# Experts' tokens and outputs through row tables in DRAM, with the next job's token transposes between the last down products

## The edit

Two tables of rows in DRAM, `x_rows` and `y_rows`, hold 128 rows of 4 KB for each job. After routing, each token's two row numbers are computed, and GpSimd writes the 256 tokens to their rows by four indirect DMAs. For each job GpSimd loads 128 rows as they lie, TensorE transposes them (8 transposes, placed between the two halves of the next to last down product) and ScalarE and VectorE split them. The job's output goes unweighted to `y_rows`; after all jobs four indirect DMAs fetch two rows for each token, and these are weighted, added, normed by rows, transposed and added to the residual. The selection matrices, the weight transposes, the scatter matmuls and the accumulator go. The first unit of a job no longer runs ahead. HHI and HLO have two buffers instead of one; the last two modulation tiles come after the router. `x_rows`, and the part of `y_rows` for the extra jobs, are zeroed earlier in the kernel. The dense SwiGLU uses the new order of its last units too.

```diff
+            def turn_tokens(j):
+                pe.wait_ge(xn_full, 16 * j + 16)
+                for c in range(C):
+                    last = nc.tensor.transpose(PS[6 + c // 4][:, P * (c % 4):P * (c % 4) + P], XN[:, P * c:P * c + P],
+                                               IDENT)
+                last.then_inc(xt_psum, 1)
+
-            def swiglu(phase, base, j, groups, between):
+            def swiglu(phase, base, j, groups):
+                if phase == "exp":
+                    pe.wait_ge(xhi_ready, j + 1)
+                    pe.wait_ge(x_split, j + 1)
                 for s in range(NS):
-                    if phase == "exp" and s == 1:
-                        pe.wait_ge(selT_sbuf, j + 1)
                     for n in range(4):
-                        if phase == "ffn" or s or n:
-                            gate_up(phase, base, j, s, n, groups)
+                        gate_up(phase, base, j, s, n, groups)
                         if n == 1 and s:
                             turn_hidden(base, s - 1, groups)
-                    if s:
-                        down(phase, base, j, s - 1, groups)
-                turn_hidden(base, NS - 1, groups)
-                between()
-                down(phase, base, j, NS - 1, groups)
+                    if phase == "exp" and s == 1:
+                        pe.wait_ge(down_free, j + 1)
+                    for f in range(2):
+                        if s:
+                            down(phase, base, j, s - 1, f, groups)
+                        if s == NS - 1 and f == 0:
+                            turn_hidden(base, s, groups)
+                            if phase == "exp":
+                                turn_tokens(j + 1)
+                for f in range(2):
+                    down(phase, base, j, NS - 1, f, groups)
...
             pe.wait_ge(mod_ready, 5)
-            modulation(1, 10, MOD_TILES)
...
-            def job(j):
-                swiglu("exp", NS * j + NS, j, 1, lambda: gather(j + 1))
-                turn_weights(j + 1)
-                first_unit(j + 1)
-                pe.wait_ge(ey_sbuf, j + 1)
-                for b in range(4):
-                    for half in range(2):
-                        c = 2 * b + half
-                        last = mm(PS[(6, 7, 1, 3)[b]][:, TT * half:TT * half + TT], YNAT[:, 0, P * c:P * c + P],
-                                  SELWT, start=True, stop=True)
-                    last.then_inc(scat_psum, 1)
-
+            pe.wait_ge(down_free, 1)
+            modulation(1, 10, MOD_TILES)
             pe.wait_ge(mod_ready, 6)
-            gather(0)
-            turn_weights(0)
-            first_unit(0)
+            turn_tokens(0)
             with pe.Fori(0, NE) as j:
-                job(j)
+                swiglu("exp", NS * j + NS, j, 1)
...
-            norm_sum(8)
+            turn_outputs(1)
...
             def job(j):                                             # ScalarE
                 fn(WARM[:, 1:2], WARM[:, 0:1], ACT.Silu)
-                hidden = swiglu("exp", NS * j + NS, j, 1)
-                hidden(NS - 1)
-                split("exp", 2 * FFN_LOADS, j)
-                gathered(j + 1)
-                split("exp", 2 * FFN_LOADS + 1, j)
+                swiglu("exp", NS * j + NS, j, 1)
+                tokens_high(j + 1)
+                for u in range(AHEAD):
+                    split("exp", 2 * FFN_LOADS + u, j)
                 act.wait_ge(lo_used, 2 * FFN_LOADS * (j + 1) + UNITS["exp"])
+                act.wait_ge(y_free, 16 * j + 32)
                 for half in range(2):
-                    last = fn(YNAT[:, 0, 512 * half:512 * half + 512], PS[4 + half], ACT.Copy)
-                last.then_inc(ey_sbuf, 1)
+                    last = fn(YB[:, 512 * half:512 * half + 512], PS[4 + half], ACT.Copy)
+                last.then_inc(down_free, 1)
...
+            for g in range(G):
+                act.wait_ge(pick_full[2 * g], 16)
+                fn(PICK[g][:, 0], PICK[g][:, 0], ACT.Copy, scale=SHARE[:, g, 0:1]).then_inc(pick_act, 1)
...
+            def tokens_in(j):                                       # GpSimd
+                src = x_jobs[j] if isinstance(j, int) else x_jobs[bass.ds(j, 1)].rearrange("a s d -> (a s) d")
+                pool.dma_start(XN, src).then_inc(xn_full, 16)
+
+            def job(j):
+                pool.wait_ge(xt_psum, j + 1)
+                tokens_in(j + 1)
+                pool.wait_ge(down_free, j + 2)
+                pool.dma_start(y_jobs[bass.ds(j, 1)].rearrange("a s d -> (a s) d"), YB).then_inc(y_free, 16)
+
+            pool.wait_ge(y_free, 32)
+            pool.wait_ge(hn_sbuf, 4)
+            pool.wait_ge(rows_ready, 1)
+            for g in range(G):
+                for k in range(2):
+                    nc.gpsimd.indirect_dma_start(x_rows, bass.IndirectOffsetOnAxis(ROWI[:, g, k:k + 1], 0), HN[:, g],
+                                                 None).then_inc(rows_in, 16)
+            pool.wait_ge(rows_in, 16 * 2 * G)
+            tokens_in(0)
...
+            pool.wait_ge(y_free, 16 * over + 16 * (NE + 2))
...
+            for g in range(G):
+                for k in range(2):
+                    nc.gpsimd.indirect_dma_start(PICK[g][:, k], None, y_rows,
+                                                 bass.IndirectOffsetOnAxis(ROWI[:, g, k:k + 1], 0))\
+                        .then_inc(pick_full[2 * g + k], 16)
...
+            def tokens_low(j):                                      # VectorE
+                dve.wait_ge(xhi_ready, j + 1)
                 for b in range(2):
-                    last = nc.vector.tensor_copy(XLO[:, 4 * b:4 * b + 4, 0:SLOTS],
-                                                 PS[6 + b].rearrange("p (c s) -> p c s", c=4))
+                    last = tt(XLO[:, 4 * b:4 * b + 4, 0:SLOTS], PS[6 + b].rearrange("p (c s) -> p c s", c=4),
+                              XHI[:, 4 * b:4 * b + 4, 0:SLOTS].bitcast(F32), ALU.subtract)
                 last.then_inc(x_split, 1)
```

More of the change, by code:

```diff
@@ L346, in build @@
                                                       sem("att_sbuf"))
[L347 to L354, removed]
+        hn_psum, hn_sbuf, logit_psum, second_ready, second_exp = (
+            sem("hn_psum"), sem("hn_sbuf"), sem("logit_psum"), sem("second_ready"), sem("second_exp"))
+        chosen, place_psum, jobs_ready, rows_ready = (sem("chosen"), sem("place_psum"), sem("jobs_ready"),
+                                                      sem("rows_ready"))
+        zero_ready, rows_in, xn_full, xt_psum = sem("zero_ready"), sem("rows_in"), sem("xn_full"), sem("xt_psum")
+        down_free, y_free, pick_full = (sem("down_free"), sem("y_free"),
+                                        [sem(f"pick_full{i}") for i in range(2 * G)])
+        pick_act, pick_dve = sem("pick_act"), sem("pick_dve")
+        y_out = sem("y_out")
+        dve_order, act_order, pool_order = sem("dve_order"), sem("act_order"), sem("pool_order")
         gram_psum, gram_sbuf = sem("gram_psum"), sem("gram_sbuf")
@@ L921, in swiglu, with down, by, run @@
-            def swiglu(phase, base, j, groups, between):
+            def down(phase, base, j, s, f, groups):
+                if f == 0:
+                    pe.wait_ge(hhi_ready, base + s + 1)
+                    pe.wait_ge(hlo_ready, base + s + 1)
+                def by(parts):
+                    def run(w):
+                        for g in range(groups):
+                            for half in range(2):
+                                for i, h in enumerate(parts):
+                                    last = mm(PS[4 + 2 * g + half], h[:, s % 2, f, T * g:T * g + T],
+                                              w[:, 512 * half:512 * half + 512],
+                                              start=(s == 0 and f == 0 and i == 0 and len(parts) == 2),
+                                              stop=(s == NS - 1 and f == 1 and len(parts) == 1))
+                        return last
+                    return run
+                unit(phase, down_unit(s, f), j, by((HHI, HLO)), by((HHI,)))
@@ new lines, in turn_outputs @@
+            def turn_outputs(time):
+                for c in range(C):
+                    for g in range(G):
+                        if c % 4 == 0:
+                            pe.wait_ge(yn_dve if g else yn_act, 2 * time + c // 4 + 1)
+                        last = nc.tensor.transpose(PS[YT_BANKS[c // 2]][:, TT * (c % 2) + T * g:TT * (c % 2) + T * g + T],
+                                                   YNAT[:, g, P * c:P * c + P], IDENT)
+                    if c % 2:
+                        last.then_inc(yt_psum, 1)
@@ L948, in _ @@
+            accumulate(1, 4)
+            turn_outputs(0)
             accumulate(1, 5)
@@ L1046, in _ @@
             mm(PS[5][:, 2 * NE:3 * NE], ONES, ch[:, 1], start=False, stop=True).then_inc(place_psum, 1)
[L1047 to L1071, removed]
-            def job(j):
```

(218 more changed lines are left out.)

88 lines of the change are left out of this document (41 added, 47 removed).

## What the kernel has to compute

```python
def swiglu(x, wg, wu, wd):
    return (jax.nn.silu(x @ wg) * (x @ wu)) @ wd

def top2_moe_swiglu(x, router_w, router_b, exp_wg, exp_wu, exp_wd):
    ...
    probs = jax.nn.softmax(logits, axis=-1)
    top_p, top_i = lax.top_k(probs, TOP_K)
    top_p = top_p / jnp.sum(top_p, axis=-1, keepdims=True)
    combine = jnp.sum(jax.nn.one_hot(top_i, N_EXPERTS, dtype=jnp.float32) * top_p[..., None], axis=1).astype(x.dtype)
    out = jnp.zeros_like(xt)
    for e in range(N_EXPERTS):
        out = out + combine[:, e:e + 1] * swiglu(xt, exp_wg[e], exp_wu[e], exp_wd[e])
    return out.reshape(B, T, D)
```

## The kernel as it stood

| what | before |
|---|---|
| device time, median of 3 runs | 1893.92 us (1893.42 to 1895.1) |
| profiled execution, span from first to last instruction | 1881.5 us |
| PE busy | 1750.8 us (93%) |
| VectorE (DVE) busy | 1284.2 us (68%) |
| ScalarE (ACT) busy | 983.0 us (52%) |
| GpSimd (POOL) busy | 132.6 us (7%) |
| bytes by DMA | 442.87 MB, mean 235 GB/s |
| mean granted TensorE clock | 0.967 |

### Its profile

The page is one execution under the profiler, slowest core; times in us unless marked ns, Lnnn a source line. Parts: engine busy times, 40 slices in busy tenths (PEclk is TensorE's granted clock), DMA queues, the critical chain, the costliest instruction groups (busy, mean ns, idle before and its releaser), DMA issues.

```text
span 1881.5 us, 32541 instructions
## 1 busy us (share of the span) xinstructions
PE 1750.8 (93%) x11450; PEld 1416.2 (75%) x11450; DVE 1284.2 (68%) x1902; ACT 983.0 (52%) x1354; POOL 132.6 (7%) x208
## 2 busy tenths in 40 slices
PE   4989999987889998999599999999999999999997
PEld 2767777766678886987478787878788787878785
DVE  3445666675265553221499898989898988989897
ACT  1322222321244442332278787878787777778684
POOL 0133333330000000110000000000000000000000
PEclk9999999987989999999799999999999999999998
DMA  9531111021765345324589798979798997979790
GB/s 401 228 146 42 42 42 42 3 92 56 310 222 198 136 179 227 126 95 174 229 314 377 295 367 308 372 299 372 293 379 325 348 365 307 378 284 373 304 340 23
DMA packets 61368, 442.87 MB, mean 235 GB/s; under 512 B 7008, under 2 KB 8160, under 8 KB 10080
## 3 DMA queue, kind: packets, MB, share of 16 engines
q1 hardware_dynamic: 59184, 437.81, 60.3%
q10 hardware_dynamic: 1584, 2.79, 0.4%
q0 software_dynamic: 512, 1.05, 0.2%
HBM read 438.99 MB, written 2.62 MB: 235 GB/s over the span
## 4 chain that ended last, share of the span: by engine, by line
PE 81%; DVE 11%; DMA 3%; issue 2%; ACT 2%; POOL 1%; DVEq 0%; ACTq 0%; POOLq 0%; SPq 0%
PE PS L884 34%; PE PS L913 18%; PE PS L634 4%; PE PS L611 3%; PE PS L963 3%; DMA MIX<-w_mod 3%; PE PS L1058 2%; PE PS L1081 2%; PE PS L968 2%; PE PS L901 1%; DVE MIX L1664 1%; PE PS L717 1%; PE PS L575 1%; DVE LO L1522 1%; PE PS L591 1%
## 5 line engine op out<-in xcount | busy, mean ns | idle before, releaser
L1522 DVE TENSOR_TENSOR LO<-W,HI 128x1024 fp32r<-128x1024 f32 x662 | 782.9, 1222 | 117.7 <-ACT HI L1116 70.6
L1116 ACT ACTIVATE HI<-W 128x1024 fp32r<-128x1024 f32 x662 | 689.5, 1062 | 141.7 <-PE PS L884 72.2
L884 PE MATMUL PS<-HI,XHI 128*128 128x512 f32 x970 | 393.7, 406 | 13.5 <-ACT XHI L1315 11.2
L884 PE MATMUL PS<-HI,XLO 128*128 128x512 f32 x970 | 380.9, 393 | 0.0
L884 PE MATMUL PS<-LO,XHI 128*128 128x512 f32 x970 | 294.7, 392 | 9.0 <-DVE LO L1522 8.5
L884 PEld LDWEIGHTS PS<-LO,XHI 128*128 128x128 f32 x970 | 181.2, 188 | 55.6 <-DVE LO L1522 16.3
L884 PEld LDWEIGHTS PS<-HI,XHI 128*128 128x128 f32 x970 | 183.2, 189 | 52.7 <-issue 12.9
L884 PEld LDWEIGHTS PS<-HI,XLO 128*128 128x128 f32 x970 | 183.7, 189 | 35.0
L913 PE MATMUL PS<-HI,HHI 128*128 128x512 f32 x484 | 188.9, 390 | 1.5 <-ACT HHI L1292 1.5
L913 PE MATMUL PS<-HI,HLO 128*128 128x512 f32 x484 | 188.3, 389 | 0.0
L913 PE MATMUL PS<-LO,HHI 128*128 128x512 f32 x484 | 145.5, 389 | 0.0
(11 more groups left out here) (290 smaller groups left out, 2132.5 us busy)
## 6 DMA issues: line engine op xcount, KB each, us to landing
W<-w_exp SPq DMA_DIRECT2D x298, 1024.0 KB, 5.2
W<-w_ffn SPq DMA_DIRECT2D x33, 1024.0 KB, 4.8
MIX<-w_mod SPq DMA_DIRECT2D x28, 1024.0 KB, 11.3
W<-w_mod SPq DMA_DIRECT2D x20, 1024.0 KB, 11.8
W<-w_rkv SPq DMA_DIRECT2D x8, 1792.0 KB, 7.4
W<-w_qkv SPq DMA_DIRECT2D x8, 1536.0 KB, 8.1
W<-w_o SPq DMA_DIRECT2D x1, 4096.0 KB, 12.0
W<-w_o SPq DMA_DIRECT2D x1, 3072.0 KB, 9.7
```

Source lines behind the costliest of these rows:

```text
L884: last = mm(PS[2 * (s % 2) + g], x[:, 2 * n + k, T * g:T * g + T], w[:, 512 * k:512 * k + 512], start=(n == 0 and k == 0 and i == 0 and le ...
L1116: fn(HI[:, u % NBUF], raw_unit(phase, u), ACT.Copy).then_inc(hi_ready, 1)
L1522: tt(LO[:, u % NBUF], raw_unit(phase, u), HI[:, u % NBUF].bitcast(F32), ALU.subtract)\
```

## Measured

Faster: a run takes 2.6% less time than it did.

The changed kernel takes 1846.74 us (median of 4 runs, 1837.0 to 1849.23) against 1893.67 before (4 runs, 1892.68 to 1895.1): ratio 0.9743, 95% interval 0.9719 to 0.9767, 46.9 us less. Its profiled execution took 1847.46 us with a span of 1845.9.

A forecast was written before the change was run, and what follows sets the result against it. TensorE was taken as the bound in the nine expert jobs. Gains of 50 (jobs) and 8 (ahead of them) less 5 (end) gave 53 us, plus 1 or 2 from the dense block: 1839 us, range 1823 to 1858.

The forecast's parts named there:

- The forecast of 50 us for this term: Nine expert jobs: 7.2 us of TensorE work out, 0.9 in, stall allowed; about 5.6 us gained each, 50 us in all.
- its new tail: After the last down product: store, indirect fetch, weighting, row norm and transposes in series, about 25 us against 19.5; 5 lost.
- The tokens' splits are hidden: Behind each job's eight transposes TensorE still has three down units, about 4 us, while ScalarE and VectorE split the tokens.
- The allowance for the job's start: At each job's start: no unit runs ahead and the output copy delays weight splits; 0.5 to 1 us stall per job.
- The way in which the kernel could have become slower: Job boundaries: tokens, splits and output copy queue, TensorE stands 8 us instead of 1; about 1902 us; slower given 0.04.
- The step that failed: Ahead of the first job: routing overlaps the 12.68 us modulation-weight wait, float32 gather and accumulator clearing go; 8 us gained.
- The other half of the step: Ahead of the first job: rows written to DRAM and read back, two serial transfers; a 1 MB load lands in 5.2 us.
- The dense block's new order: In the dense block: the new order of its last units gains 1 or 2 us more.
- The weight stream held: In the jobs: the stream must rise from about 340 to 380 GB/s, row traffic included, and should hold.

## Afterwards

### Why the prediction was right in its range, and where it was not

The change takes a matmul gather and a matmul scatter out of every expert job and puts eight transposes in their place; 1839 us was forecast and 1846.7 measured (before 1893.7).

**The cause of the gain: TensorE's work in the jobs.** Gather, weight transposes and scatter took 7.21 us a job, the eight transposes take 0.87, and the nine jobs went from 916.2 to 867.5 us. That TensorE's work sets the jobs' time was tested both ways: with 32 transposes a job added the jobs grew by 30.4 of the 31.5 us put in; with 4.1 us a job of additions put back on VectorE, about what the change took from it, they grew by 8.8 of 36.8. The forecast of 50 us for this term met 48.7, and that close by some luck: it counts weight transposes and scatter nine times, but the ninth (3.7 us) stand behind the last down product, in the 19.5 us that the forecast set against its new tail, so they are in the sum twice; the stall of the next paragraphs came out smaller than allowed and made up for most of it.

**The tokens' splits are hidden, as forecast.** The step said that three down units behind the transposes cover ScalarE's and VectorE's work on the tokens. With the transposes moved behind the last down product TensorE waited 2.7 us a job for the tokens' low parts, and the jobs took 24.1 us longer, in part because the granted clock was 0.98 over the jobs instead of 1.00. Three units were not needed: with the old order of the last units, which leaves two, the jobs were 1.3 us longer in the one run made.

**The allowance for the job's start was a little too large.** 0.5 to 1 us of new stall a job was allowed. By rows, matmuls and transposes of a job come to 11 x 8.43 us (2.72 + 0.22 + 2.77 + 2.72 a step, the same before and after), with gather, weight transposes and scatter 99.9 before and with the eight transposes 93.6 after; a job's period was 102.1 and 96.2. So 2.2 us a job stood open before and 2.6 after: 0.4 more. What stands open at a job's start is the copy of the last job's output, a load of ScalarE's function table (1.28 us) and the split of the third unit into its HI and LO parts, one behind the other. The Trainium skill, ScalarE: Activation LUTs, section "What ACT_TABLE_LOAD costs", puts a table load at about 1283 ns; the trace agrees (1.28 us). The way in which the kernel could have become slower by the forecast, 8 us of stall a job, was this chain; it is a third of that.

**The step that failed: 8 us to be gained ahead of the first job.** From the projection's end to the first expert unit the stretch went from 58.8 us (65.1 in a second profile of before, with the clock down early) to 66.9. In the one profile with the changed kernel's front in which the clock held through the sum of the norm ahead of the router, as in the first profile of before, it was 61.1: with the clock alike, 2.3 us were lost instead of 8 gained. The forecast read the 12.68 us of waiting for modulation weights as time that the router spent behind them. They were the last to end there, but not alone: beside them ran the norm, which the router needs anyway. Moved out of the way, the wait freed almost nothing: the router's product began 28.2 us behind the projection's end, 28.6 before, and 28.8 with the tiles put back, each time with the clock up through the norm's sum. And the move had a price that the forecast had put at nothing. Without the tiles TensorE stood mostly idle beside the norm (busy for 0.61 of 5 us in one profile), and the router's product took 6.64 us at a granted clock of 0.50 (1.2 GHz) in all five profiles with the tiles moved, against 3.55 and 4.97 us at 0.96 and 0.67 before and 3.59 at 0.95 with the tiles put back. That the tiles' place is the reason rests on these eight profiles, of which one run moves nothing but the tiles.

The other half of the step came out even. Writing the rows and reading them back was taken as two transfers of about 5 us. From the first indirect store to the landed tokens it took 14.0 us (933.95 to 947.93): four issues of 1 us each on GpSimd one behind the other, 3.4 us until the last had landed, 5.8 us for the load. Together with a shorter chain of routing arithmetic and without the float32 gather this replaced the old path at about its length: from the end of the router's product to the first unit 24.8 to 27.0 us in the five profiles, 26.6 in both profiles of before. The Trainium skill, DMA: Bandwidth & Descriptors, section "Anatomy of one DMA — SWDGE (gpsimd) path", gives such a transfer a fixed cost of about 2.0 us plus its bytes over 436 GB/s, which makes an estimate of 3.2 us for 512 KB. The trace comes near it where little else moved: the load took 3.5 to 3.6 us in four of the six profiles with row tables. In two it took 5.0 and 5.8, while the DMA engines moved 279 and 271 GB/s in all (178 and 215 in two of the short ones), so other loads were landing beside it.

**The tail was mis-sized by little.** 5 us lost were forecast, 3.2 measured (22.7 us from the last down product to the last residual add against 19.5). The dense block's new order, forecast at 1 or 2 us, shows nothing: its stretch was 0.2 to 0.4 us shorter, and profiles with the new order differ by more than 1 us among themselves.

**The weight stream held, as forecast:** 356 to 385 GB/s in the jobs, and no expert weight was waited for on the chain.

Against the second profile of before the terms close: jobs -49.1, end +3.3, ahead of the jobs +1.8, up to the projection -2.0, sum -46.0, the difference of the spans 1891.9 and 1845.9. The 2.0 of the first stages is no effect of the change: the same program differed by 3.6 there.

### What to carry to other kernels

Where TensorE runs through without a gap, selection by matmul costs its full length, and a row table in DRAM costs only what cannot be laid beside other work; the place of the first dependent step (here transposes with two or three units of other work behind them) decides whether that holds. A long wait on the chain of waits is worth only the distance to the chain that ends next: before taking it as gain, look for what else has to be done by its end. Work moved away from ahead of a dependent matmul can also take TensorE's clock with it (here 3 us on the router's product). Where two profiles of one program can differ by 10 us, stages are compared between profiles in which the clock did the same.

### What the hardware showed beside this

In two profiles of one unchanged program the granted clock was 1.00 in the one and 0.66 in the other while the same 16 matmuls of the norm's sum ran (3.7 against 5.6 us). In the second it fell shortly before 900 us, at the end of 5 us in which TensorE had been busy for 1.87; in the first no stretch of 5 us from 885 to 905 had it busy for less than 3.10, and it stayed at 1.00 there. Of the four runs of the changed kernel the one of 1837.0 us had a mean granted clock of 0.966, those of 1846.0 to 1849.2 us 0.955 to 0.958.

An indirect store of 128 rows of 4 KB held GpSimd for 0.95 to 1.04 us with 0.3 us between two, and the four together had landed 3.4 us after the last was issued, in five of six profiles; in the sixth one store held it for 2.00 us and the four had landed after 7.5.
